# A fourth projection tile ahead of the head loop, and the delta-rule chains of heads 0 and 1 at other slots, in a hybrid attention and DeltaNet block

**Profiler page.** How to read it: one execution, slowest core, us unless ns; L and a number is a source line. 1 busy time by engine, 2 the same in 40 slices (tenths; PEclk the granted TensorE clock), 3 DMA queues, 4 the chain that set the end, 5 groups by cost and what they waited for, 6 DMA issues and landing times.

```text
span 1253.0 us, 16076 instructions; the slowest of 8 cores (1236.9 to 1253.0 us)
## 1 busy us (share of the span) xinstructions
PE 1135.9 (91%) x5842; PEld 944.8 (75%) x5842; DVE 766.0 (61%) x1974; ACT 506.7 (40%) x897; POOL 402.8 (32%) x316
## 2 busy tenths in 40 slices
PE   5376688789999999999999999999999999999885
PEld 3255466677888788888887888888888888888763
DVE  3898966844864586457735681369136913592566
ACT  6666643142523243334333333333333323333654
POOL 1212214411245124512551145214521452245342
PEclk9798898879999999999999999999999999999998
DMA  8979804522145214531363134112401240127584
GB/s 283 335 237 309 306 12 110 143 75 85 43 136 159 93 43 122 161 113 43 100 179 118 35 93 126 36 49 92 127 30 55 85 134 26 59 85 189 173 278 150
DMA packets 61041, 157.47 MB, mean 126 GB/s; under 512 B 7305, under 2 KB 7305, under 8 KB 55457
## 3 DMA queue, kind: packets, MB, share of 16 engines
q1 hardware_dynamic: 60962, 156.45, 40.5%
HBM read 155.30 MB, written 1.12 MB: 125 GB/s over the span
## 4 chain that ended last, share of the span: by engine, by line
PE 74%; DVE 13%; ACT 4%; DMA 4%; issue 2%; POOL 1%; SPq 0%; DVEq 0%; ACTq 0%; POOLq 0%
PE ps L683 50%; PE ps L732 5%; DVE ada L1237 4%; PE ps L788 2%; DMA ada<-in_w_mod 2%; PE ps L882 2%; PE ps L774 2%; DMA wo_raw<-in_w_out 2%; PE ps L860 1%; PE ps L784 1%; PE ps L848 1%; PE ps L803 1%; DVE small L1444 1%; ACT ada L941 1%; DVE small L1438 1%
## 5 line engine op out<-in xcount | busy, mean ns | idle before, releaser
L683 PE MATMUL ps<-lo_hi 128*128 128x512 f32 x3168 | 809.9, 404 | 52.1 <-DVE lo_hi L1250 45.4
L683 PEld LDWEIGHTS ps<-lo_hi 128*128 128x128 f32 x3168 | 587.6, 191 | 181.9 <-issue 70.5
L603 POOL TENSOR_TENSOR lo_hi<-w_raw,lo_hi 128x512 fp32r<-128x512 f32 x120 | 156.0, 1300 | 527.7 <-ACT lo_hi L957 527.7
L608 POOL TENSOR_TENSOR lo_hi<-own_raw,lo_hi 128x512 fp32r<-128x512 f32 x128 | 168.5, 1329 | 153.2 <-ACT lo_hi L965 152.7
L965 ACT ACTIVATE lo_hi<-own_raw 128x512 fp32r<-128x512 f32 x128 | 79.7, 629 | 184.0 <-DMA own_raw<-in_w_own 182.9
L957 ACT ACTIVATE lo_hi<-w_raw 128x512 fp32r<-128x512 f32 x120 | 75.0, 625 | 66.4 <-DMA w_raw<-in_w_main 66.2
L1438 DVE TENSOR_TENSOR small<-g_nt,small 128x24 f32<-128x24 f32 (+23 forms) x464 | 100.3, 253 | 1.1
L1064 ACT ACTIVATE small<-ps 128x128 f32<-128x128 f32 x64 | 17.7, 277 | 203.2 <-PE ps L803 203.2
L1444 DVE TENSOR_TENSOR small<-small 128x24 f32<-128x24 f32 (+23 forms) x464 | 95.0, 241 | 1.1
L732 PE MATMUL ps<-lo_hi 128*128 128x384 f32 x384 | 95.4, 357 | 0.0
L1501 DVE SCALAR_TENSOR_TENSOR small<-small,egl,ps 128x128 f32<-128x128 f32 x48 | 16.7, 347 | 107.7 <-PE ps L806 107.7
(11 more groups left out here) (237 smaller groups left out, 1474.0 us busy)
## 6 DMA issues: line engine op xcount, KB each, us to landing
ada<-in_w_mod SPq DMA_DIRECT2D x32, 1024.0 KB, 13.9
own_raw<-in_w_own SPq DMA_DIRECT2D x128, 256.0 KB, 3.9
w_raw<-in_w_main SPq DMA_DIRECT2D x126, 256.0 KB, 2.9
mixed<-in_w_gate SPq DMA_DIRECT2D x64, 256.0 KB, 2.8
wo_raw<-in_w_out SPq DMA_DIRECT2D x32, 512.0 KB, 7.9
x_rows<-in_x_all SPq DMA_DIRECT2D x8, 1024.0 KB, 16.0
rows_bc<-rows_scratch SPq DMA_DIRECT2D x16, 512.0 KB, 5.4
own_raw<-in_w_main SPq DMA_DIRECT2D x6, 256.0 KB, 8.8
```

Of the source, the lines that this page charges most:

```text
L603: pool.tensor_tensor(wr_lo[:, i % W_RING, :, :], w_raw[:, i % W_RING, :, :], wr_hi[:, i % W_RING, :, :].bitcast(F32), ALU.subtract).then_i ...
L608: pool.tensor_tensor(own_lo[:, o % OWN_RING, :], own_raw[:, o % OWN_RING, :], own_hi[:, o % OWN_RING, :].bitcast(F32), ALU.subtract).then_ ...
L683: mm = pe.matmul(half(to, g), w, half(h[:, kt, :], g), start=(kt == 0 and n == 0), stop=(kt == KT - 1 and n == 2))
```

**Timings so far.**

| what | value |
|---|---|
| time, median of 3 runs | 1255.71 us (1254.59 to 1278.6) |
| the profiled execution's own time | 1254.74 us |
| span of its slowest core (core 4) | 1253.0 us (the cores: 1236.9 to 1253.0) |
| PE, DVE, ACT, POOL busy | 91%, 61%, 40%, 32% of the span |
| 63 to 94 us: PE, DVE busy, clock, DMA share | 22.48 us, 29.87 us, 0.94, 0.75 |
| 140 to 156 us: PE, DVE busy, clock, DMA share | 12.81 us, 14.92 us, 1.00, 0.81 |
| 281 to 344 us: PE busy, clock | 61.35 us, 1.00 |
| 533 to 1000 us: PE busy, clock | 463.50 us, 1.00 |

**Reference program.**

```python
h = rmsnorm(x, norm_g) * (1.0 + scale) + shift     # scale, shift, gate = split(silu(c) @ w_ada + b_ada)
p = h @ w_in                                       # x: 1024 x 2048, float32
fq, fk, fv, fz, ff, gq, gk, gv, gz, ga, gb = split_cols(p)
fox_o = forgetting_attention(fq, fk, fv, ff, ...) * silu(fz)     # 8 heads of 128
gdn_o = gated_deltanet(gq, gk, gv, ga, gb, ...) * silu(gz)       # 8 heads of 128
x = x + gate * (concat(fox_o, gdn_o) @ w_out)
out = rmsnorm(x, final_g)

# gated DeltaNet: causal conv (4 taps) and silu on q, k, v; q, k L2-normed; a chunked delta rule:
#   A = I + strict_lower(beta * K K^T * decay);  solve A [u, w] = [beta V, beta K exp(gc)]
#   for each chunk: v_new = u - w S;  o = q exp(gc) S + attn v_new;  S = S exp(g_last) + K_dec^T v_new
```

**Modification.** The begin multiplies four tiles in place of three: the attention key tile of head 0, until now slots 0 to 15 of period 0, is the fourth. Period 0 therefore has the slots 16 to 63. The four tiles' weights come in a tensor of their own, two kt at a time (512 KB, a ring of three). The loads of x are interleaved with those of `w_mod`, and the row scale of x is no longer a VectorE pass: ScalarE writes it into a diagonal matrix, and the transpose on TensorE multiplies by that matrix. VectorE forms the low parts of h some tiles later than before.

For head 0 the chain's steps move from the slots 12 to 59 to the slots 20 to 64, its attention steps 17 slots later, and the last output steps into period 1. Its decay row is spread over the partitions by a matmul and no longer by way of DRAM. Head 1's chain no longer starts in period 0 but in slot 4 of period 1. In both, a scan block takes two slots in place of three. The `w_gate` sums move to the periods of heads 1 to 4. From head 2 on, the order is nearly as before. The diff, cut to what the text speaks of:

```diff
-        w_raw = sb("w_raw", [P, W_RING, 4, P], F32, begin)
-        own_raw = sb("own_raw", [P, OWN_RING, HALF], F32, begin)
+        raw = sb("raw", [P, (W_RING + OWN_RING) * HALF], F32, begin)
         x_rows = sb("x_rows", [P, NB, D], F32, begin)
         sb("begin_pad_w", [P, (W_RING + OWN_RING) * HALF], F32, begin)
         ada = sb("ada", [P, 6, D], F32, begin)
         c_all = sb("c_all", [P, D], F32, begin)
         t_turned = sb("t_turned", [P, 256], F32, begin)
         x_ss, x_ln, x_rstd = (sb(n, [P, NB], F32, begin) for n in ("x_ss", "x_ln", "x_rstd"))
+        diag = sb("diag", [P, 2, P], F32, begin)
...
+        x_junk, c_row = xT[:, :, SEQ - P:SEQ], ada[0:1, 5, :]
...
-        base_c = small[:, 10:12, :].rearrange("p a b -> p (a b)")
-        base_tmp = small[:, 12:14, :].rearrange("p a b -> p (a b)")
+        def base_pair(m, i):
+
+            at = mixed[:, 12 + 2 * i:14 + 2 * i, :] if m == 0 else small[:, 10 + 2 * i:12 + 2 * i, :]
+            return at.rearrange("p a b -> p (a b)")
...
-        BEGIN = 12
-        BEGIN_LOADS = (1, 5, 13, 21)
-        BEGIN_SPLITS = (2, 6, 10)
-        LAST_PIECE = 16 * (H - 1) + 8
...
-            if m:
+            if m > 1:
                 return {4: (9,), 5: (10,), 6: (11,), 7: (12,), 9: (4,), 10: (16,), 11: (13,), 12: (14,), 13: (15,)}\
                     .get(slot, (slot - 5,) if slot > 22 else ())
-            return {12: (0, 1, 2, 3), 13: (17, 4, 5, 6), 14: range(7, 15), 23: (15,), 28: (18,), 29: (19,), 30: (20,),
-                    31: (21,), 32: (22, 23), 33: (24,), 34: (25, 26), 35: (27,), 36: (28, 29), 37: (30,),
-                    38: (31, 32), 39: (33,), 40: (34, 35)}.get(slot, (slot - 5,) if slot > 40 else ())
+            if m == 1:
+                table, scan = {4: (0,), 5: (1, 101), 6: (2, 100), 7: (3, 17), 8: (5,), 9: (6, 7), 10: (8,), 11: (4, 9),
+                               12: (16, 10), 13: (11,), 14: (12,), 16: (13,), 18: (14,), 20: (15,),
+                               30: (18,), 31: (19,), 32: (20,), 33: (21,)}, 34
+            else:
+                table, scan = {20: (0,), 21: (1,), 22: (2, 100, 101, 17, 3), 23: (5, 6), 24: (4, 7), 25: (8,),
+                               26: (16, 9), 28: (10,), 29: (11,), 31: (12,), 34: (13,), 35: (14,), 37: (15,),
+                               45: (18,), 46: (19,), 47: (20,), 48: (21,)}, 49
+            j, second = divmod(slot - scan, 2)
+            if 0 <= j < NB:
+                at = SCAN0 + 3 * j
+                return ((at + 2,) if j < NB - 1 else ()) if second else (at, at + 1)
+            if m == 1 and slot >= 50:
+                return (slot - 5,)
+            return table.get(slot, ())
+
+        def late_steps(m, slot):
+
+            return (OUT0 + slot - 1,) if m == 1 and 1 <= slot <= 5 else ()
...
-            return 0 if m else 4
+            return (21, 6)[m] if m < 2 else 0
+
+        def fox_late(m):
+            return (17, 3)[m] if m < 2 else 0
 
         def early_steps(m, slot):
 
-            if m == H - 1:
+            if m == H - 1 or m == 0:
                 return ()
-            return {52: (0,), 54: (1,), 55: (2,), 56: (3,), 57: (5,), 58: (6, 7), 59: (17, 8)}.get(slot, ())
+            return {52: (0,), 54: (1, 101), 55: (2,), 56: (100, 3), 57: (5,), 58: (6, 7), 59: (17, 8)}.get(slot, ())
...
+        def slots(m):
+
+            return range(0 if m else KT, SLOTS)
...
-            t = i % 3
-            return w_ring[:, t, :, :].rearrange("p a b -> p (a b)") if i // 3 % 2 == 0 else own_ring[:, t, :]
+        def begin_place(g, ring):
+
+            return ring[:, g % BEGIN_RING * 8 * P:(g % BEGIN_RING + 1) * 8 * P]
...
-                if n == 4:
-                    sp.wait_ge(x_squared, NB)
+                for tb in range(NB):
+                    if X_PLACES[tb] == n:
+                        load_x(tb)
                 if n == 5:
                     sp.wait_ge(c_spread, 1)
                 if n >= 6:
                     sp.wait_ge(mod_summed, n - 5)
                 sp.dma_start(ada[:, n % 6, :], w_mod[n]).then_inc(ada_loaded[n % 6], 16)
                 if n in BEGIN_LOADS:
-                    for i in range(3):
-                        load_begin(3 * BEGIN_LOADS.index(n) + i)
-            for i in range(2):
...
-                    sp.dma_start(rows_bc[:, :], rows_dram[0, 0:1, :].to_broadcast([P, SEQ])).then_inc(dec_in, 16)
...
-                        mm = pe.transpose(turned_x(tb, half_kt)[:, k, :], blk(x_rows[:, tb, :], half_kt * KT // 2 + k),
-                                          ident[:, :])
+                        mm = pe.matmul(turned_x(tb, half_kt)[:, k, :], blk(x_rows[:, tb, :], half_kt * KT // 2 + k),
+                                       diag[:, tb % 2, :], start=True, stop=True)
...
+            begin_tiles = (pair[0], mAB, pair[1], mCD)
             for kt in range(KT):
-                for t in range(3):
-                    i = 3 * (kt // 4) + t
-                    pe.wait_ge(begin_lo, i + 1)
-                    pe.wait_ge(h_lo_done, kt + 1)
-                    at = slice(kt % 4 * P, (kt % 4 + 1) * P)
-                    tile_step(begin_tiles[t], begin_place(i, wr_hi, own_hi)[:, at],
-                              begin_place(i, wr_lo, own_lo)[:, at], kt, begin_used)
+                pe.wait_ge(begin_lo, kt // 2 + 1)
+                pe.wait_ge(h_lo_done, kt + 1 if kt < KT - 1 else KT + 1)
+                for t in range(4):
+                    at = slice((2 * t + kt % 2) * P, (2 * t + kt % 2 + 1) * P)
+                    for n in range(3):
+                        mm = tile_pass(begin_tiles[t], begin_place(kt // 2, begin_hi_ring)[:, at],
+                                       begin_place(kt // 2, begin_lo_ring)[:, at], kt, n)
+                    if kt == KT - 1:
+                        mm.then_inc(begin_tile, 1)
+                if kt % 2 == 1 and kt < KT - 1:
+                    mm.then_inc(begin_used, 1)
...
+                elif tile == 1 and m == 0:
+                    pe.wait_ge(conv_first, 2)
...
+                    if m == 0 and slot == GATES_SUM + 1:
+                        pe.wait_ge(gates_dve, GATES_DVE)
+                        pe.wait_ge(gates_act, GATES_ACT)
+                        for g in range(2):
+                            mm = pe.matmul((mA, mB)[g], ones[32:33, :], half(g_u[32:33, :], g), start=True, stop=True)
+                        mm.then_inc(gates_turned, 1)
...
+                act.wait_ge(x_norm, 2 * tb + 2)
+                if tb >= 2:
+                    act.wait_ge(x_turned, 2 * tb - 2)
+                act.activation(diag[:, tb % 2, :], ident[:, :], ACT.Copy, scale=x_rstd[:, tb:tb + 1]).then_inc(x_diag, 1)
...
+                    if n == 1:
+                        act.activation(g_nt[:, :], tile_pair(-1, 3), ACT.Copy)
...
-            def scale_x(tb):
-                dve.wait_ge(x_norm, 2 * tb + 2)
-                dve.tensor_scalar(x_rows[:, tb, :], x_rows[:, tb, :], x_rstd[:, tb:tb + 1], None, ALU.mult)\
-                    .then_inc(x_scaled, 1)
...
-            for tb in range(NB):
-                scale_x(tb)
-                if tb:
-                    take_x(tb - 1)
-            take_x(NB - 1)
             dve.wait_ge(silu_c, 2)
             dve.wait_ge(dve_consts, 10)
-            for kt in range(KT):
-                mod_tile(2 * kt)
-                if kt == KT - 1:
-                    split_h(kt - 1)
-                mod_tile(2 * kt + 1)
-                mod_cols(kt)
-                if 0 < kt < KT - 1:
-                    split_h(kt - 1)
+            for n in range(2 * KT):
+                mod_tile(n)
+                if n % 2 == 1:
+                    mod_cols(n // 2)
+                for tb in range(NB):
+                    if X_PLACES[tb] == n:
+                        take_x(tb)
+                if n in LO_AFTER:
+                    split_h(LO_AFTER[n])
+            split_h(KT - 2)
...
             for i in range(1, TAPS):
                 conv_tap_of(0, 0, i)
+            gates()
+            for i in range(1, TAPS):
+                conv_tap_of(0, 1, i)
             for m in range(H):
-                for slot in range(SLOTS):
+                for slot in slots(m):
...
-                    if m < CHUNKS and GATE0 <= slot < GATE0 + KT:
-                        gate_piece_of(m, slot - GATE0)
-                    if m < CHUNKS and slot == GATE_ROW + 1:
-                        gate_bias(m)
+                    if m in GATE_HEADS and GATE0 <= slot < GATE0 + KT:
+                        gate_piece_of(m - 1, slot - GATE0)
+                    if m in GATE_HEADS and slot == GATE_ROW + 1:
+                        gate_bias(m - 1)
...
-    tiles = [head(gdn[1], 0), gates, head(gdn[2], 0)]
+    first = np.stack([by_kt(t) for t in (head(gdn[1], 0), gates, head(gdn[2], 0), head(fox[1], 0))], axis=1)
+    w_begin = np.stack([first[:, :, k:k + 2].reshape(P, 8 * P) for k in range(0, KT, 2)])
+    tiles = []
```

(79 more changed lines are left out.)

295 lines of the change are left out of this document (171 added, 124 removed).

**Estimate beforehand.** Bounds: DMA and VectorE nearly level in the begin, head 0's chain in period 0, then TensorE. Gains of 22 + 46 + 4 = 72 us less about 40 us of losses leave about 32 us: 1224 us, range 1207 to 1244.

**Effect.** Faster: a run takes 1.4% less time than it did.

The changed kernel takes 1237.26 us (median of 4 runs, 1237.11 to 1238.64) against 1255.55 us before: the ratio is 0.9857, 95% interval 0.9845 to 0.9869, so about 18 us faster. That is faster by less than 2%; 1224 us were forecast, within 1207 to 1244. The ratios here compare fast runs alone; in a few executions the cores of one die show a lower clock and take longer.

What follows compares the result with a forecast made beforehand.

Steps and rivals of the forecast that it cites:

- The fourth tile fills idle time of the begin: Begin: 16 slots, 22 us, leave period 0 and go where TensorE is idle.
- The begin ends 4 us sooner: Begin's end: about 3 us more loading against 10 us of x scaling off VectorE and better ordered loads; 4 us earlier.
- Period 0 loses about 38 us to waits and clock, against 46 before: Period 0: waits of 10, 10 and 8 us plus 10 us for the low clock, where 46 us were lost before.
- The expected 10 us of waits before the gates' sums and key steps: Period 0: TensorE would wait 10 us for head 0's chain before the gates' sums and key steps.
- the 10 us before the inversion: Period 0: some 10 us of waits, a chain of about 75 us against about 63 us of slots 16 to 45.
- The tight chain of head 1 costs a few us: Period 1: head 1's tight chain would cost a few us more.
- The range: Whole kernel: between 1207 and 1244 us, 8 times in 10.
- a gain of over 2%: Whole kernel: faster by over 2%, chance 0.65.
- within 2%: Whole kernel: time within 2% of the kernel before, chance 0.31.

**Why the gain was 18 us and not 32.**

The main cause of the gain is work moved ahead of the moment when a chain delivers, and the main cause of its being small is what the late chain of the next head costs. The chain of head 0 (convolution, gates, decays, key steps, base solve on VectorE), counted from the end of the first tile of the begin, took 75.9 us before and 70.0 after, and its solve ended at 240.5 and 235.9 us. Before, TensorE came to the inversion after 28 slots of period 0 and waited until 240.6 us; after the change it has 17 slots more behind it and comes at 239.2 us without a wait. With the inversion alone put six slots sooner, TensorE waited 9.9 us for the solve and the kernel took 1250.4 us, 10 us of the 18 us gain gone. Of a lead of 40.7 us at the start of period 1, that period took back 17.4 us.

The lead on core 4 as a sum. From the begin's last matmul to the first own-query step of period 1 the kernel before took 361.1 - 167.3 = 193.8 us, the kernel after 320.4 - 169.9 = 150.5 us, 43.3 us less. Sixteen slots of 1.39 us are 22.2 us of it; the other 21.1 us are waits and low clock no longer paid. The begin's end, 2.6 us later, leaves 40.7. Period 1 takes 17.4 us of it and the rest of the span 6.4: 1.6 up to the last period and 4.8 in it, where the own-query steps of this core took 51.7 us against 45.4 (on core 0 44.9 against 44.6).

How the 21.1 us divide is not shown. The six slots above show that the place of the inversion is worth about 10 us. Two other parts of the change work in the same stretch, and no run has them alone: the decay rows are spread by a matmul of 1.9 us and no longer through DRAM (8.5 us, in a chain that is now 5.9 us shorter), and the `w_gate` sums that held VectorE from 242.2 to 249.6 us before, ahead of the inversion's second step, are gone from period 0.

Point by point:

- **The fourth tile fills idle time of the begin.** Right but for the tail. With 84 of its 96 matmuls left out (19 us at full clock) the begin ended 1.2 us sooner and the kernel took 1236.9 us against 1237.3.
- **The begin ends 4 us sooner.** Wrong: 2.6 us later. First, 164.6 us, taken for the begin's end before, was only the end of its first tile; the last of the three ended at 167.3 us. Second, the matmuls behind VectorE's last work were left out of the account. VectorE's last low part was done at 161.3 us, 1.5 us sooner than before, but TensorE then had 8.6 us left and not 4.5. Third, VectorE's head start was spent. It began its `w_mod` products 31 us sooner and ended them at 157.0 us, against 158.7: in between it waited 15.4 us for transposed x, 9.8 us for `w_mod` loads and 7.5 us behind a weight load that ScalarE stood 13.1 us for; from 104 us on it was full. Whether that load, put sooner, would bring the end forward is open: the run meant for it moved another load, which nobody waited for, and took 1238.9 us.
- **Period 0 loses about 38 us to waits and clock, against 46 before.** Right in kind, too dark in size: 21.1 us came back and not 8. (From the begin's end as it was, 167.3 us, the loss before is 43 us and not 46.) The expected 10 us of waits before the gates' sums and key steps were not there (TensorE was busy 30.77 of 31 us from 188 to 219 us), nor the 10 us before the inversion. That wait was to come from a chain of 75 us from the begin's end against 63 us of slots. The 75 us counted from the end of the first tile; so counted the chain took 70.0 us, and it starts 4.0 us ahead of the begin's end, so that 66 us of it were left for TensorE to cover. It took 69.3 us from there to the inversion. The waits left were 4.7 us for pieces of weights, 3.6 of it for one that ScalarE split behind a q step and a table load of 1.28 us, 1.5 us for a copy of ScalarE in the scan, and 3.1 us for VectorE in seven scan slots. The page "ScalarE: Activation LUTs" of the Trainium skill, section "What ACT_TABLE_LOAD costs", gives about 1283 ns for such a load; the trace agrees with 1283 ns.
- **The tight chain of head 1 costs a few us.** This is the step that failed most: period 1 took 145.5 us against 128.1. 6.7 us of that came through a queue that the prediction did not look at. The `w_gate` sums of head 1 stood on VectorE behind the base solve, which now runs until 349 us inside period 1. A `w_gate` load waits for the first sum, the load queue is in order, and the own-query weights behind it came late; TensorE stood 7.6 us at once and ran at half clock until 364 us. With those sums and their loads 8 slots later the period took 138.8 us and the kernel 1232.3 us. With the loads alone taken out (and part of the output gate with them) it was 138.7 us on the same core, up to 143.7 on another, and the kernel took 1231.6 us, so these 6.7 us are the queue's: VectorE's sums stood where they were. "PSUM — Partial Sum Buffer" of the Trainium skill, section "Engine vs sequencer instructions", calls the queues of ScalarE, VectorE and GpSimd strict FIFO; this trace has the first `w_gate` sum at 349.7 us, right behind the solve's last copy on VectorE. SyncE's loads behaved the same, with 11.4 us behind one wait.
- The other 10.7 us of period 1 stayed in both of those runs. With the sums 8 slots later the waits name the scan's in-slot products (4.9 us), the inversion's wait for the solve (2.2 us), the q sums (1.6 us), and the clock was at 0.70 to 0.87 from 352 to 360 us: 7.6 us more idle time and 3.4 us more for the same number of matmuls than in the kernel before. That this is the price of a chain that starts in slot 4 of its own period and not in slot 52 of the one before is read from the waits; no run gave head 1 its earlier slots back, since they do not exist with 48 slots in period 0. This part is argued, not shown, and so is what the `w_gate` sums on VectorE add to it.
- **The range held, the forecast of 1224 us missed by 13.** Its errors went both ways: 13 us too dark in period 0, 6.6 us too bright in the begin, some 15 us too bright in period 1, and 6.4 us behind it on core 4 that it had no term for. That two errors of 13 and 15 us nearly cancelled is luck. It gave 0.65 to a gain of over 2% and 0.31 to the outcome that came, within 2%.

Placing the first steps alone does not do it. In the kernel before, with 64 slots and three tiles, the early chain steps put four slots later took the wait of 6.3 us at the key steps away and raised the one before the inversion from 5.8 to 10.1 us; the kernel took 1261.4 us, 0.4% slower. What helped is to have more tile work ahead of the moment when the chain is ready. Whether a later inversion alone, with three tiles in the begin, would have given part of the gain is not shown.

**To carry to other kernels.**

Find the moment when a latency-bound chain delivers, and count how much independent work the full engine has ahead of its first use; work moved from behind that point to ahead of it is gained, and moving the use itself earlier costs about the slots moved or more (six slots, 8.3 us of work, cost 10 us, 8 to 13 by the intervals; TensorE waited 9.9 us and its clock was at 0.50 from 236 to 244 us). When a chain is put later, look at everything that stands behind it in the same in-order engine, and at loads that wait for that: a side job's buffer wait can hold up the main job's weights. Where an engine waits for a load, find the issue that its wait names before moving one: the loads of one line look alike. And when an engine gets less to do, count what the next engine still has behind its last piece.

**What the runs showed of the hardware.**

- A standstill of TensorE of about 8 us (348 to 356 us) was followed by 8 us at 1.2 GHz in which it was busy 7.95 us. A tile step of six matmuls took 2.67 us there and 1.39 at full clock, so those 8 us did the work of about 4 (an estimate): the gap cost half as much again behind it.
- The same kernel on two cores came through nearly the same waits of period 1 (7.0 and 8.2 us) at different clocks, 0.50 from 356 to 368 us on one and 0.86 to 1.00 on the other, and the period took 143.7 and 138.7 us.
- Eight cores loading at once: core 4 took 319 to 342 GB/s in each stretch from 31 to 140 us. The median `w_mod` load of 1 MB needed 15.0 us from issue to landing there, where 1 MB alone is 3.1 us at 340 GB/s (an estimate); `w_mod` has a ring of six, so several were under way together.
